# Splitting the fourth output-projection unit of the softmax layers inside the loop over heads instead of behind it

**Profiler page.** One profiled execution on the slowest core, in us unless ns is written; L12 is line 12 of the kernel. 1 busy time (PEld: TensorE's weight loads), 2 busy tenths in 40 slices (PEclk: granted clock), 3 DMA queues, 4 the chain that ended last, 5 costly groups with the idle time before them and its releaser, 6 DMA issues. The chain is left out here.

```text
span 2487.3 us, 33588 instructions
## 1 busy us (share of the span) xinstructions
PE 2424.9 (97%) x13444; PEld 2077.1 (84%) x13444; DVE 1700.1 (68%) x1817; ACT 1436.1 (58%) x1603; POOL 78.3 (3%) x94
## 2 busy tenths in 40 slices
PE   8999999999999999999989999999999999999998
PEld 6889978787888888888878889888898789888897
DVE  4665566788888988888985755556546664557554
ACT  5444354488888888888855544454544544456442
POOL 0000010000000000000000200000000000002000
PEclk9999999999999999999999999999999999999999
DMA  8256552599999999999965355552655165552552
GB/s 309 69 188 204 186 206 70 185 364 342 345 341 358 323 350 351 340 348 338 353 234 188 102 195 186 170 195 85 216 190 190 65 212 186 179 197 94 191 187 101
DMA packets 241906, 555.49 MB, mean 223 GB/s; under 512 B 10760, under 2 KB 36768, under 8 KB 241440
## 3 DMA queue, kind: packets, MB, share of 16 engines
q1 hardware_dynamic: 241696, 552.41, 64.3%
HBM read 551.31 MB, written 1.07 MB: 222 GB/s over the span
## 5 line engine op out<-in xcount | busy, mean ns | idle before, releaser
L1833 DVE TENSOR_TENSOR wlo<-raw,whi 128x2048 fp32r<-128x2048 f32 x488 | 1118.4, 2300 | 466.9 <-ACT whi L1460 466.1
L1460 ACT ACTIVATE whi<-raw 128x2048 fp32r<-128x2048 f32 x488 | 935.6, 1924 | 569.4 <-issue 168.3
L931 PE MATMUL bank<-xt_hi,wlo 128*128 128x256 f32 x1056 | 298.9, 283 | 0.0
L931 PE MATMUL bank<-xt_lo,whi 128*128 128x256 f32 x1056 | 298.8, 283 | 0.0
L931 PE MATMUL bank<-xt_hi,whi 128*128 128x256 f32 x1056 | 298.8, 283 | 0.0
L777 PE MATMUL bank<-whi,xt_hi 128*128 128x512 f32 (+1 forms) x528 | 204.7, 388 | 6.4 <-DVE wlo L1839 3.0
L931 PEld LDWEIGHTS bank<-xt_lo,whi 128*128 128x128 f32 x1056 | 202.6, 192 | 1.1
L931 PEld LDWEIGHTS bank<-xt_hi,whi 128*128 128x128 f32 x1056 | 202.6, 192 | 1.1
L931 PEld LDWEIGHTS bank<-xt_hi,wlo 128*128 128x128 f32 x1056 | 202.6, 192 | 0.0
L777 PE MATMUL bank<-wlo,xt_hi 128*128 128x512 f32 (+1 forms) x528 | 199.0, 377 | 0.0
L777 PE MATMUL bank<-whi,xt_lo 128*128 128x512 f32 (+1 forms) x528 | 198.8, 376 | 0.0
(11 more groups left out here) (304 smaller groups left out, 4012.8 us busy)
## 6 DMA issues: line engine op xcount, KB each, us to landing
raw<-in_moe_wg SPq DMA_DIRECT2D x88, 1024.0 KB, 6.1
raw<-in_moe_wu SPq DMA_DIRECT2D x88, 1024.0 KB, 6.1
raw<-in_moe_wd SPq DMA_DIRECT2D x88, 1024.0 KB, 5.7
raw<-in_mlp_w_up SPq DMA_DIRECT2D x64, 1024.0 KB, 5.4
raw<-in_mlp_w_down SPq DMA_DIRECT2D x64, 1024.0 KB, 4.9
raw<-in_diff_w_in SPq DMA_DIRECT2D x24, 1024.0 KB, 5.6
raw<-in_w_in SPq DMA_DIRECT2D x19, 1024.0 KB, 8.2
raw<-in_moba_w_in SPq DMA_DIRECT2D x12, 1024.0 KB, 5.1
```

The source lines that it names most:

```text
L931: mm = pe.matmul(bank[b + f // 2][:, f % 2 * S:(f % 2 + 1) * S], w[:, k, f * P:(f + 1) * P], a[:, kx, :], start=(kx == 0 and i == 0 and f ...
L1460: act.activation(whi[u % NH][:, :], raw[u % NR][:, :], ACT.Copy).then_inc(hi_ready[u % NR], 2)
L1833: dve.tensor_tensor(wlo[u % NR][:, :], raw[u % NR][:, :], whi[u % NH][:, :].bitcast(F32), ALU.subtract).then_inc(lo_ready[u % NR], 2)
```

**Starting point.**

| | before |
|---|---|
| median of 3 runs (lowest to highest) | 2488.59 us (2486.31 to 2489.14) |
| profiled execution, its time / its span | 2489.14 us / 2487.3 us |
| TensorE busy (PE) | 2424.9 us, 97% |
| VectorE busy (DVE) | 1700.1 us, 68% |
| ScalarE busy (ACT) | 1436.1 us, 58% |
| granted TensorE clock, mean | 0.997 of full speed |

**Computes.**

```
a = rms_norm(h, attn_norm_g[i])
q, k, v = split(a @ w_in)             # rotary position coding on q and k
p = softmax(mask(q @ k.T))            # 16 score heads; differential: p1 - lam * p2
h = h + (p @ v) @ w_out               # w_out: 1024 x 1024
h = h + relu(rms_norm(h) @ w_up)**2 @ w_down
```

**Modification.** The exception for the last unit is dropped: in the softmax layers both halves of the split of `w_out`'s fourth unit are now done by ScalarE and VectorE inside the loop over heads, at the iterations of `late_used`: 8 and 12 in the DIFF and MOBA layers, 6 and 9 in the SWA layer. The split behind the loop goes away there. The hybrid layers keep their split behind the loop (its unit is written with index 0 instead of -1; the chunk has one unit, so it is the same).

```diff
--- before.py
+++ after.py
@@ -1591,8 +1591,7 @@
                         act.wait_ge(pt_done, s + 1)
                         act.activation(pt[:, s % 4], pt_bank(l, j)[:, 0:384], ACT.Copy).then_inc(pt_ready, 1)
                     for u, half in late_used(l, i):
-                        if kind == HYB or u != PLAN.proj[l][-1][-1]:
-                            hi(u + NH, (half,))
+                        hi(u + NH, (half,))
                     if i < late_parts(l):
                         c, j, t = late_part(l, i)
                         if j == len(PLAN.proj[l][c]) - 1:
@@ -1793,8 +1792,6 @@
                 soft_heads(l)
                 for s in (2, 3):
                     turn_mixed(l, s)
-                if KIND[l] != HYB:
-                    hi(PLAN.proj[l][-1][-1] + NH, (0, 1))
                 norms(PLAN.out[l], 3 * l + 2, KIND[l] != HYB)
                 if l == 1:
                     for t in range(NT):
@@ -2168,8 +2165,7 @@
                         dve.tensor_copy(pt[:, s % 4], pt_bank(l, j)[:, 0:384]).then_inc(pt_ready, 1)
                     if i >= late_parts(l) and kind != HYB:
                         for u, half in late_used(l, i):
-                            if u != PLAN.proj[l][-1][-1]:
-                                lo(u + NH, (half,))
+                            lo(u + NH, (half,))
                     if i == 4 and kind == HYB:
                         asked_early = early_sums(l)
                     if i == 5 and kind == HYB:
@@ -2495,7 +2491,9 @@
                 soft_heads(l)
                 turn_mixed(l, 2)
                 turn_mixed(l, 3)
-                lo(PLAN.proj[l][-1][-1] + NH, (0, 1))
+                if KIND[l] == HYB:
+
+                    lo(PLAN.proj[l][-1][0] + NH, (0, 1))
                 if l == 0:
                     for t in range(NT):
                         dve.wait_ge(x_loaded[t], 16)
```

**Forecast.** VectorE was taken to set the pace in the DIFF loops, with TensorE following; 4.8 us there plus 1.3 us in MOBA and SWA made 2488.6 + 6.1 = 2494.7 us, stated as 2494.5 us, in 8 of 10 cases between 2489.0 and 2499.0 us.

**Effect.** The edit cost 0.57% of the run time.

| | before | after |
|---|---|---|
| median of the timed runs (lowest to highest) | 2487.45 us (2481.74 to 2489.14) | 2501.64 us (2498.56 to 2502.25) |
| ratio, 95% interval | | 1.0057 (1.0042 to 1.0073) |
| profiled execution: time / span | 2489.14 / 2487.3 us | 2492.89 / 2491.1 us |
| TensorE busy | 2424.9 us | 2426.9 us |

What follows compares the result with a forecast made beforehand.

Steps and rivals of the forecast that it cites:

- nothing is gained behind the loop: Behind the loop: the half splits cost nothing there, so moving them can save TensorE next to nothing.
- VectorE sets the pace in the two differential layers, at 4.8 us for both: DIFF loops: VectorE has no slack, so both halves delay each loop by about 2.4 us, 4.8 us for two layers.
- the two other layers cost 1.3 us together: MOBA and SWA loops: idle time covers 2.2 of 4.8 us; half of the remaining 2.6 us is counted, 1.3 us.
- ScalarE's copies run ahead and add nothing: Softmax loops: ScalarE's copies are shorter than VectorE's halves and run ahead of them, so nothing is added for them.
- a delay costs as much as it lasts, so that the clock needs no term: Softmax loops: only delays were summed, 4.8 + 1.3 = 6.1 us, with no term for TensorE's clock.
- a term of 1.2 us: Softmax loops: one half split on VectorE takes about 1.2 us from start to start.

**Why the prediction was wrong.**

The forecast was 2494.5 us, 0.25% slower, with a range up to 2499.0 us; 2501.64 us was measured, 0.57% slower (1.0042 to 1.0073 times before). That it would be slower was right, but the forecast had 6.1 us where 14.2 us were measured. Of these, some 9.1 us are the delay that VectorE's new work in the loops gives TensorE at full clock, and some 5 us are TensorE's clock. Two things are missing in the forecast, and the larger is the clock. In the loops over heads of layer 3 (block attention) and layer 4 (sliding window), the halves of the weight split that VectorE now does there leave TensorE idle for 2.09 us and 1.36 us, and stretches at half of its clock can follow. Over the runs of the change the clock's loss, (1 - mean granted clock) x time, is 13.7 us against 7.7 us before, and with TensorE's idle moments there filled by useless products the kernel took 2496.70 us, 4.9 us less. Nothing of this stood in the forecast. The other is the engines' own time, 9.1 us in place of 6.1 us, because VectorE waits for ScalarE's copy before each new half in layer 3.

- **That nothing is gained behind the loop: right.** No layer's output product became earlier: the delay that a loop had built up changed by less than 0.1 us from there to the first product behind the output projection.
- **That VectorE sets the pace in the two differential layers, at 4.8 us for both: right, and a little high.** With the move in these two layers alone the kernel took 2491.07 us, 4.5 us more than before (ratio 1.0009 to 1.0028), at the clock of before (0.9969). A pair of heads takes VectorE 3.43 us without a half split and 4.54 us with it, with no idle time in either, and each loop takes 2.17 us longer.
- **That the two other layers cost 1.3 us together, since VectorE's idle time there hides part: wrong in size.** At full clock, with the stalls filled, layer 3 lost 3.42 us and layer 4 1.28 us, 4.7 us together. The idle time before a score read (VectorE taking attention scores from TensorE) was counted as room for the half. But VectorE takes its program in order, and the half could not start when VectorE became free; it waited first for ScalarE's copy. And what was left uncovered was halved because later pairs have idle time; in layer 3 nothing was made up later, as the delay of 1.79 us stayed until the second half added 1.63 us. In layer 4 the prediction also took rows that stand ahead of the new halves. The read that really follows the first half is at 1947.90 us of the trace before, with the same 0.91 us by luck, and the one behind the second half has 1.30 us of idle time, not 0.19 us, so that this half cost almost nothing (timeline of VectorE before):

```profile
1955.36 0.35 DVE L2157 CUSTOM_DVE_ANT_0 z<-bank,cst,minus_sinks 128x128 f32<-128x128 f32 x1 [1.30 <-PE bank L1368]
```

- **That ScalarE's copies run ahead and add nothing: wrong as far as VectorE goes.** In layer 3 VectorE stood idle for 1.37 us until the copy was there and then worked 1.15 us on the half, so that a term of 1.2 us was really 2.5 us at this place, of which the loop could take up the 0.71 us for which VectorE had been idle. At the second half the wait was 0.90 us at full clock, in layer 4 1.01 us. The copies themselves are free: with ScalarE's copies alone in layer 3's loop and VectorE's halves behind it, the kernel took 2486.41 us, the same as before (ratio 0.9987 to 1.0005).
- **That a delay costs as much as it lasts, so that the clock needs no term: wrong, and the largest miss.** Against the trace before, layer 3's loop took 6.21 us longer: 1.79 us until the stall's end and 4.42 us behind it, in a stretch of 10.24 us at half clock, with TensorE busy all the while. At full clock the loop took 3.42 us longer, so the slow stretch is worth 2.8 us here. With the move in layer 3 alone the kernel was 8.1 us slower than before, with the same stall (2.10 us) and the same half clock in its trace; without layer 3 it was 7.5 us better than the whole change.

That the stall causes the drop, and is not merely near it, was tried by giving TensorE useless products in just the places where it idled. With three stalls filled, layers 3 and 4 ran at full clock in the trace, the clock's loss went back to that of before (8.7 against 9.1 us in the same set of runs), and the kernel took 2496.70 us, about 5 us less than the change although TensorE had more to do; the intervals of the two ratios to before overlap at their edges (up to 1.0050 and from 1.0042). With only the first one filled, the clock held there and fell at the next stall, of 1.42 us.

The Trainium skill (page "TensorE: Matmul & The Clock Gate", section "HAM oscillation — how this bites in real kernels") tells of a matmul kernel whose waits for data, of about 3 to 5 us, let the clock drop again and again, so that each wait is followed by throttled time. This case's trace agrees in kind, with a shorter wait: 2.09 us of idle, then 10.24 us with a granted clock of 0.50, the lower of the two levels, 1.2 against 2.4 GHz.

The sum that would have held: 2 x 2.2 us in the differential layers, 3.42 us in layer 3 and 1.28 us in layer 4 are 9.1 us of the engines' own time; with the stalls filled, the kernel was 9.4 us above before. The other 5 us of the 14.2 us are the clock. An estimate from all runs gives the same: over 13 executions of the change the time rises by 0.75 us for each us of the clock's loss (correlation 0.93), and with this taken off every run, the whole change is 9.1 us above before, the move in layer 3 alone 3.7 us, and the move in the three other layers 5.4 us.

What stays open is when a stall brings a drop. The two traces with 2.1 us of idle in layer 3 both have one. Of three traces with 1.36 or 1.37 us of idle in layer 4, one has a drop, of 3.41 us, and its loop takes 2.49 us longer instead of 1.27 us. And an idle moment of 1.57 us ahead of layer 2's loop, which the change does not touch, stands in all eight traces; in two of them a drop of 3.41 us begins at its end, in the trace before none does:

```profile
1300.09 0.50 PE L777 MATMUL bank<-whi,xt_hi 128*128 128x512 f32 x1 [1.57 <-DVE xt_lo L1850]
```

So idle time makes a drop possible and not certain, and the 5 us are a mean over executions; the traces place 2.8 us of them in layer 3 and up to 1.2 us in layer 4. The means of the clock's loss before differ between the sets (7.7 and 9.1 us), so the split between clock and engines is good to one or two us.

**What to carry to other kernels.**

An operation put into a loop of an in-order engine costs its own time and the wait in front of it: look up when its input will be there at that place of the program, not how long the engine that makes it takes. A moment of idle time on TensorE in a dense stretch can cost more than it lasts, by what the clock does afterwards; compare the granted clock by stages, and put TensorE's stalls, not only busy shares, on the bill. And two single traces may differ by as much as the effect in code that did not change, so compare the changed stages, not the spans.

**What the runs showed of the hardware that was not expected.**

- One idle moment of 2.09 us between dense stretches was followed by 10.24 us at half clock, although TensorE was busy throughout that stretch. The loop lost 1.79 us until the stall's end and 4.42 us behind it, of which 1.63 us came at full clock as well, so that the slow stretch itself cost 2.8 us.
- The same idle moment does not always bring a drop: 1.57 us of idle, in all eight traces at the same place of the program, came with 3.41 us at half clock from its end on in two of them.
- A product of 128 x 128 float32 by 128 columns came as two matmuls in the trace: 16 of them were 32 matmuls and took 3.67 us, 0.23 us each.
- Useless work on the busiest engine made the kernel faster: about 4.8 us of extra products (21 x 0.23 us) put into idle moments, and a median about 5 us lower (2496.70 against 2501.64 us; the intervals overlap at their edges).
